# The first feed-forward products of each pair of weight panels, by seven half-block products in place of eight

## The diff under test

The two panels of a pair, the gate's and the gated half's, form a 2 by 2 matrix of blocks together with the two halves of the 1,024 input features: each block has 512 inputs by 128 outputs. The activations form a 2 by 2 matrix too, the input halves by two halves of 288 tokens. The product of the two is now formed by seven block products with sums of blocks in place of eight plain ones. The sums of x's blocks are made once per stage, while the stage before ends. The sums of the weights' blocks are made for every pair: `second_sums` and `third_sums` on VectorE. VectorE also forms the four remainders of a pair; only in the first pair of each part does GpSimd make sums and remainders (`first_pair`). ScalarE makes the upper parts and copies four half tiles within PSUM and out of it.

The 22 pairs of a stage now come in three parts of 8, 8 and 6. After each part its eight output tiles are formed over the part's 8 or 6 chunks and added to x, so that x is updated three times per stage. The division by the norm is applied to the gate before the activation, and for the gated half at the update of x. The upper part of u is copied by ScalarE rather than VectorE. Where a feed-forward stage follows a mixer or the embedding gate, those loops are written out and make the blocks of x chunk by chunk. A few small matmuls (`touch`) are added at the first pairs. Output projections still use `upper`, `lower` and `products`.

```diff
-FF_PARTS = [(0, 6), (6, 12), (12, 17), (17, 22)]
+PARTS = [(0, 8), (8, 16), (16, 22)]
+HT = T // 2
+HALVES = (slice(0, HT), slice(HT, T))
...
+            def first_lower(part, i):
+                s, g = part.slot(i), part.g0 + i
+                pool.wait_ge(g_hi, 4 * g + 1)
+                pool.tensor_tensor(wlo[:, s, :, :], raw[:, 2 * part.half(i), :, :], whi[:, s, :, :].bitcast(F32),
+                                   ALU.subtract).then_inc(first_lo, 1)
+
+            def first_pair(part):
+                g, h, rw = part.g0, 2 * part.half(0), raw_pair(part, 0)
+                first_lower(part, 0)
+                if part.q:
+                    pool.wait_ge(w_done, 7 * g)
+                for s in (h, h + 1):
+                    pool.wait_ge(raw_ready[s], part.loaded(0, s))
+                pool.tensor_tensor(flat_g(g2f, 0), rw[:, 0:4:3, :], rw[:, 2:3, :].to_broadcast([P, 2, 512]),
+                                   ALU.add).then_inc(first_sum, 1)
+                pool.wait_ge(first_sum, 4 * part.k + 1)
+                pool.tensor_scalar(flat_g(g2f, 0), flat_g(g2f, 0), -1.0, None, ALU.mult).then_inc(first_sum, 1)
+                pool.wait_ge(first_sum, 4 * part.k + 2)
+                pool.tensor_tensor(flat_g(g3f, 0)[:, 0, :], flat_g(g2f, 0)[:, 1, :], rw[:, 0, :],
+                                   ALU.subtract).then_inc(first_sum, 1)
+                pool.wait_ge(g_hi, 4 * g + 2)
+                pool.wait_ge(first_sum, 4 * part.k + 3)
+                pool.tensor_tensor(flat_g(g2l, 0), flat_g(g2f, 0), flat_g(g2h, 0).bitcast(F32), ALU.subtract).then_inc(first_lo, 1)
+                pool.tensor_tensor(flat_g(g3f, 0)[:, 1, :], rw[:, 1, :], flat_g(g3f, 0)[:, 0, :],
+                                   ALU.subtract).then_inc(first_sum, 1)
+                pool.wait_ge(g_hi, 4 * g + 3)
+                pool.wait_ge(first_sum, 4 * part.k + 4)
+                pool.tensor_tensor(flat_g(g3l, 0), flat_g(g3f, 0), flat_g(g3h, 0).bitcast(F32), ALU.subtract).then_inc(first_lo, 1)
+                pool.wait_ge(g_hi, 4 * g + 4)
+                pool.tensor_tensor(g4l[:, :, :].rearrange("p c m -> p (c m)"), rw[:, 3, :],
+                                   g4h[:, :, :].rearrange("p c m -> p (c m)").bitcast(F32), ALU.subtract).then_inc(first_lo, 1)
+
+            def ffn(f):
+                for part in PART[f]:
+                    first_pair(part)
+                    for k in range(8):
+                        lower(part.p + k, 0, part.n)
             for l in (0, 1):
...
+            def first_upper(part, i, free=None):
+                s, g, h = part.slot(i), part.g0 + i, 2 * part.half(i)
+                act.wait_ge(raw_ready[h], part.loaded(i, h))
+                if i < 2:
+                    act.wait_ge(panel_used, part.p - 1 + i if free is None else free)
+                else:
+                    act.wait_ge(w_done, 7 * (g - 2) + 4)
+                act.activation(whi[:, s, :, :], raw[:, h, :, :], ACT.Copy).then_inc(g_hi, 1)
+
+            def second_upper(part, i):
+                if i:
+                    act.wait_ge(g_sum, part.blocks(i, 1))
+                else:
+                    act.wait_ge(first_sum, 4 * part.k + 2)
+                act.activation(flat_g(g2h, i), flat_g(g2f, i), ACT.Copy).then_inc(g_hi, 1)
+
+            def third_upper(part, i):
+                if i:
+                    act.wait_ge(g_sum, part.blocks(i, 3))
+                else:
+                    act.wait_ge(first_sum, 4 * part.k + 4)
+                act.activation(flat_g(g3h, i), flat_g(g3f, i), ACT.Copy).then_inc(g_hi, 1)
+
+            def fourth_upper(part, i):
+                g, h = part.g0 + i, 2 * part.half(i) + 1
+                if i:
+                    act.wait_ge(raw_ready[h], part.loaded(i, h))
+                    act.wait_ge(w_done, 7 * g)
+                act.activation(blocks(g4h), raw_pair(part, i)[:, 3, :], ACT.Copy).then_inc(g_hi, 1)
+
+            def first_pair(part, free=None):
+                first_upper(part, 0, free)
+                second_upper(part, 0)
+                third_upper(part, 0)
+                fourth_upper(part, 0)
+
+            def copied(part, i, n, after, dst, src):
+                act.wait_ge(w_done, 7 * (part.g0 + i) + after)
+                act.activation(dst, src, ACT.Copy).then_inc(w_copied, 1)
+
+            def u_upper(part, i):
+                act.wait_ge(w_ub, part.g0 + i + 1)
+                act.activation(uh[:, i, :], ub[:, :], ACT.Copy).then_inc(uh_done, 1)
+
+            def ffn(f, norm, last_upper):
+                for part in PART[f]:
+                    for i in range(part.n):
+                        g, more = part.g0 + i, i + 1 < part.n
+                        A, C, B, D_ = [ps[:, part.bank(i) + k, 0:HT] for k in range(4)]
+                        if i:
+                            fourth_upper(part, i)
+                        copied(part, i, 1, 1, B, A)
+                        if i:
+                            u_upper(part, i - 1)
+                        if g:
+                            act.wait_ge(w_act, 2 * g - 1)
+                        copied(part, i, 2, 2, p5[:, :], D_)
+                        if more:
+                            first_upper(part, i + 1)
+                        else:
+                            act.wait_ge(w_done, 7 * (g - 1) + 4)
+                            upper(part.p, 0, part.n)
+                        copied(part, i, 3, 3, C, B)
+                        if more:
+                            second_upper(part, i + 1)
+                        if i == 0 and part.q == 0 and f:
+                            root(norm, D, bank=1)
+                        if more:
+                            third_upper(part, i + 1)
+                        copied(part, i, 4, 5, D_, B)
+                        if i == 0 and part.q == 0 and not f:
+                            root(norm, D, bank=1)
+                        act.wait_ge(w_act, 2 * g + 2)
+                        if g:
+                            act.wait_ge(w_ub, g)
+                        act.activation(sA[:, :], tA[:, :], ACT.Silu).then_inc(silu_done, 1)
+                    u_upper(part, part.n - 1)
+                    upper(part.p + 1, 0, part.n)
+                    for k in range(2, 8):
+                        upper(part.p + k, 0, part.n)
+                    if part.q < 2:
+                        first_pair(PART[f][part.q + 1])
+                    else:
+                        upper(part.p + 8, 0, last_upper)
+
...
+            def second_sums(part, i):
+                g, rw = part.g0 + i, raw_pair(part, i)
+                for s in (0, 1):
+                    s += 2 * part.half(i)
+                    dve.wait_ge(raw_ready[s], part.loaded(i, s))
+                if g > 1:
+                    dve.wait_ge(w_done, 7 * (g - 2) + 5)
+                dve.scalar_tensor_tensor(out=flat_g(g2f, i), in0=rw[:, 0:4:3, :], scalar=-1.0,
+                                         in1=rw[:, 2:3, :].to_broadcast([P, 2, 512]), op0=ALU.mult,
+                                         op1=ALU.subtract).then_inc(g_sum, 1)
+
+            def third_sums(part, i):
+                g, rw = part.g0 + i, raw_pair(part, i)
+                if g > 1:
+                    dve.wait_ge(w_done, 7 * (g - 2) + 6)
+                dve.wait_ge(g_sum, part.blocks(i, 1))
+                dve.tensor_tensor(flat_g(g3f, i)[:, 0, :], flat_g(g2f, i)[:, 1, :], rw[:, 0, :],
+                                  ALU.subtract).then_inc(g_sum, 1)
+                dve.wait_ge(g_sum, part.blocks(i, 2))
+                dve.tensor_tensor(flat_g(g3f, i)[:, 1, :], rw[:, 1, :], flat_g(g3f, i)[:, 0, :],
+                                  ALU.subtract).then_inc(g_sum, 1)
+
+            def first_lower(part, i):
+                s = part.slot(i)
+                dve.wait_ge(g_hi, 4 * (part.g0 + i) + 1)
+                dve.tensor_tensor(wlo[:, s, :, :], raw[:, 2 * part.half(i), :, :], whi[:, s, :, :].bitcast(F32),
+                                  ALU.subtract).then_inc(g_lo, 1)
+
+            def second_lower(part, i):
+                dve.wait_ge(g_hi, 4 * (part.g0 + i) + 2)
+                dve.tensor_tensor(flat_g(g2l, i), flat_g(g2f, i), flat_g(g2h, i).bitcast(F32), ALU.subtract).then_inc(g_lo, 1)
+
+            def third_lower(part, i):
+                dve.wait_ge(g_hi, 4 * (part.g0 + i) + 3)
+                dve.wait_ge(g_sum, part.blocks(i, 3))
+                dve.tensor_tensor(flat_g(g3l, i), flat_g(g3f, i), flat_g(g3h, i).bitcast(F32), ALU.subtract).then_inc(g_lo, 1)
+
+            def fourth_lower(part, i):
+                dve.wait_ge(g_hi, 4 * (part.g0 + i) + 4)
+                dve.tensor_tensor(blocks(g4l), raw_pair(part, i)[:, 3, :], blocks(g4h).bitcast(F32),
+                                  ALU.subtract).then_inc(g_lo, 1)
+
+            def gated(part, i):
+
+                g, b = part.g0 + i, part.bank(i)
+                dve.wait_ge(silu_done, g + 1)
```

(192 more changed lines are left out.)

452 lines of the change are left out of this document (282 added, 170 removed).

## The computation

```python
def rmsnorm(x, g):
    x32 = x.astype(jnp.float32)
    y = x32 * lax.rsqrt(jnp.mean(x32 * x32, axis=-1, keepdims=True) + NORM_EPS)
    return (y * g.astype(jnp.float32)).astype(x.dtype)

def swiglu(h, w_in, w_out):
    a, b = jnp.split(h @ w_in, 2, axis=-1)
    return (jax.nn.silu(a) * b) @ w_out

    for i in range(DEPTH):                       # 2 layers: MLA, then mLSTM
        for g in range(2):                       # 512 prompt tokens, 64 sample tokens
            x = x + 0.5 * swiglu(rmsnorm(x, g_ffa[i]), w_ffa_in[i], w_ffa_out[i])
            h = rmsnorm(x, g_mix[i])
            ...                                  # the mixer of the layer
            x = x + mix
            x = x + 0.5 * swiglu(rmsnorm(x, g_ffb[i]), w_ffb_in[i], w_ffb_out[i])
            gate = jax.nn.sigmoid(rmsnorm(x, g_ple[i]) @ w_ple_gate[i])
            x = x + gate * (ps[g][i] @ w_ple_proj[i])
```

## The kernel as it stood

| | before |
|---|---|
| time, median of 3 (us) | 2635.42 (2631.83 to 2636.64) |
| span of the profiled execution (us) | 2629.4 |
| PE busy | 2569.5 us, 98% |
| DVE busy | 1398.9 us, 53% |
| ACT busy | 673.1 us, 26% |
| POOL busy | 919.9 us, 35% |
| PE share of the chain that ended last | 92% |
| 50 to 330 us: PE / DVE / ACT / POOL busy of 280 us | 280.00 / 152.44 / 58.46 / 109.78 |
| mean DMA rate | 82 GB/s |

### One profiled run, no edit

One profiled execution on the slowest core, in us unless ns is written; L12 is line 12 of the kernel. 1 busy time (PEld: TensorE's weight loads), 2 busy tenths in 40 slices (PEclk: granted clock), 3 DMA queues, 4 the chain that ended last, 5 costly groups with the idle time before them and its releaser, 6 DMA issues.

```text
span 2629.4 us, 47578 instructions
## 1 busy us (share of the span) xinstructions
PE 2569.5 (98%) x18565; PEld 2454.6 (93%) x18565; DVE 1398.9 (53%) x1641; ACT 673.1 (26%) x1043; POOL 919.9 (35%) x528
## 2 busy tenths in 40 slices
PE   8999999999899999999998999999999999999998
PEld 7999999876788999999998999999987899999998
DVE  5555433887554755552366555434334675554336
ACT  3222112444333222221123222212133222221122
POOL 2343334112330434333333334343322334333342
PEclk9999999999999999999999999999999999999999
DMA  4222223223231232222222222223323332222221
GB/s 142 87 81 81 75 84 88 45 50 79 80 111 52 81 88 80 86 70 82 84 87 81 81 86 80 74 83 92 97 57 101 93 88 81 84 83 70 88 89 64
DMA packets 411262, 215.72 MB, mean 82 GB/s; under 512 B 40597, under 2 KB 408346, under 8 KB 411162
## 3 DMA queue, kind: packets, MB, share of 16 engines
q1 hardware_dynamic: 405158, 209.17, 27.9%
q10 hardware_dynamic: 2420, 3.37, 0.4%
q0 software_dynamic: 3584, 1.84, 0.4%
HBM read 206.57 MB, written 7.76 MB: 82 GB/s over the span
## 4 chain that ended last, share of the span: by engine, by line
PE 92%; DVE 5%; ACT 1%; issue 1%; DMA 0%; SPq 0%; DVEq 0%; ACTq 0%
PE ps L1972 27%; PE ps L1977 27%; PE ps L1974 27%; PE ps L899 2%; DVE st L517 1%; PE ps L813 1%; PE ps L775 1%; PE ps L764 1%; PE ps L1444 1%; PE ps L861 1%; PE ps L883 1%; PE ps L862 1%; PE ps L865 1%; PE ps L1456 1%; DVE PP L530 1%
## 5 line engine op out<-in xcount | busy, mean ns | idle before, releaser
L1622 POOL TENSOR_TENSOR wlo<-raw,whi 128x1024 fp32r<-128x1024 f32 (+3 forms) x383 | 830.9, 2170 | 1434.8 <-ACT whi L1662 1434.8
L1972 PE MATMUL ps<-xh,whi 128*128 128x320 f32 x3568 | 763.7, 295 | 8.0 <-DVE xl L1803 6.8
L1977 PE MATMUL ps<-xh,wlo 128*128 128x320 f32 x3568 | 760.6, 294 | 0.0
L1974 PE MATMUL ps<-xl,whi 128*128 128x320 f32 x3568 | 760.6, 294 | 0.0
L1662 ACT ACTIVATE whi<-raw 128x1024 fp32r<-128x1024 f32 (+3 forms) x383 | 366.4, 957 | 1485.2 <-PE ps L1977 1471.8
L1972 PEld LDWEIGHTS ps<-xh,whi 128*128 128x128 f32 x3568 | 546.3, 188 | 10.2 <-issue 4.8
L1977 PEld LDWEIGHTS ps<-xh,wlo 128*128 128x128 f32 x3568 | 546.6, 188 | 0.0
L1974 PEld LDWEIGHTS ps<-xl,whi 128*128 128x128 f32 x3568 | 544.9, 188 | 0.0
L1977 PE MATMUL ps<-uh,wlo 128*128 128x320 f32 (+1 forms) x1408 | 299.7, 294 | 0.0
L1974 PE MATMUL ps<-ul,whi 128*128 128x320 f32 (+1 forms) x1408 | 299.6, 294 | 0.0
L1972 PE MATMUL ps<-uh,whi 128*128 128x320 f32 (+1 forms) x1408 | 299.0, 293 | 0.0
(11 more groups left out here) (342 smaller groups left out, 2375.9 us busy)
## 6 DMA issues: line engine op xcount, KB each, us to landing
raw<-in_w_ffa_in SPq DMA_DIRECT2D x88, 512.0 KB
raw<-in_w_ffb_in SPq DMA_DIRECT2D x88, 512.0 KB
pages<-in_cache_ckv SPq DMA_DIRECT2D x128, 128.0 KB, 2.0
raw<-in_w_ffa_out SPq DMA_DIRECT2D x32, 384.0 KB
raw<-in_w_ffb_out SPq DMA_DIRECT2D x32, 384.0 KB
raw<-in_w_mlstm_in SPq DMA_DIRECT2D x24, 512.0 KB
raw<-in_w_ffa_out SPq DMA_DIRECT2D x32, 320.0 KB
raw<-in_w_ffb_out SPq DMA_DIRECT2D x32, 320.0 KB
```

What stands on the lines that cost most here:

```text
L1622: pool.tensor_tensor(lo[:, 0:n, :], raw[:, p % RAW, 0:n, :], hi[:, 0:n, :].bitcast(F32), ALU.subtract).then_inc(wlo_ready, 1)
L1972: mm(out[:, t], hi[:, n, :], xh_n[:, t], start=first and n == 0, stop=False)
L1974: mm(out[:, t], hi[:, n, :], xl_n[:, t], start=False, stop=False)
L1977: ins = mm(out[:, t], lo[:, n, :], xh_n[:, t], start=False, stop=end)
```

## Expected

TensorE was taken to bound the feed-forward parts before, VectorE's loop the steady pairs after. 2635 - 139 + 48 + 83 + 25 - 10 = 2642, put at 2645 us, range 2580 to 2690.

## On the chip

New time over old: 1.0395, so slower.

The kernel after takes 2738.11 us (median of 4, 2732.3 to 2743.89), the kernel before 2633.62 us on the same chip (2629.67 to 2636.64). The ratio is 1.0395, with a 95% interval of 1.0374 to 1.0417: the change makes the kernel 104 us slower. The forecast was 2645 us with a range up to 2690.

The account below looks back on a forecast made before the run.

Parts of the forecast that it names:

- The saving: Feed-forward pairs on TensorE: 84 matmuls in place of 96, 11.05 us in place of 12.6, 139 us less over 88 pairs.
- VectorE's loop: Steady pairs: VectorE's instructions and a wait close in about 11.8 us, over TensorE's 11.05; about 64 pairs, +48 us.
- The starts of the parts: First pair of each part: GpSimd's serial chain of 16.6 us leaves TensorE waiting 7 us, twelve parts, +83 us.
- The output tiles of the last part: Six-chunk output panels: 4.7 us each, VectorE needs about 5.7; four times about 6 us, +25 us with extra small matmuls.
- Taking 10 us off: Stage starts: part of the forecast waits existed before the change, so 10 us are subtracted.
- The strongest rival at the start: Rival set after the traces, at part starts: ScalarE or the blocks of x are as late as GpSimd; no chance given.
- The rival that the clock alone takes much: Rival set after the traces, at part starts: TensorE's lowered clock is a loss by itself; no size or chance given.

## Afterwards

### Why the kernel got slower, and why the prediction missed it

The main cause of the measured 104 us is the serial chain on GpSimd in the first pair of each of the twelve parts. Seven instructions one behind the other, of which five with 1,024 columns take 2.3 to 2.8 us each, last 16.6 us with two ScalarE copies between them, and TensorE, which sets the end, has work for only about 9 of them. With those instructions cut to an eighth of their columns, all waits and the amount of work of the other engines kept (so part of the sums and remainders of 12 pairs left out), the kernel took 2617.8 us in place of 2738.1 and was 0.6% faster than the kernel before. By the traces 111 of the 171 us that the starts of the parts cost went with it. Point by point:

- The saving was forecast at 139 us, from 12 matmuls fewer in each of 88 pairs, at the pace of before. By the traces it is 128 us. The matmuls of 288 columns start 0.1328 us apart, those of 320 and 256 columns before did 0.1311 to 0.1317, so a pair takes 11.16 us and not 11.05.
- VectorE's loop (eleven instructions and a wait for ScalarE, put at 11.8 us) was to outlast TensorE's 11.05 us and to cost 48 us. That was wrong. The loop turns in 11.16 us, TensorE's own pace, and costs nothing. The eleven instructions take 9.4 us of it and not 10.2, since the next one starts 1.13 us after one of 1.22 us. The wait of 1.8 us for ScalarE does not lengthen the loop: ScalarE's copy in front of that upper part itself waits for one of TensorE's products.
- The starts of the parts were put at 7 us each, 83 us in all; they cost 171 us. This is the term that failed most. The mechanism and the wait of a start within a stage were right: 7.2 us measured. The size failed in two ways. A start within a stage also loses 3.1 us in slow matmuls, so it costs 10.3 us; with GpSimd's instructions short in these eight the kernel took 77 us less. And the four starts of a stage are not like the others: 12 to 19 us of waits and 5 to 8 us of slow matmuls stand there, 86 us in all, as GpSimd's chain, the blocks of x and ScalarE's other work come together. With GpSimd short there too, these four parts took 30 us less and the kernel 43.
- The output tiles of the last part were right in kind and near in size. VectorE was put at 5.7 us per tile and needs 6.2 to 7.0; these tiles hold 29 us of waits and slow matmuls, against 25 forecast. All output tiles take 38 us more than before, the rest by a slower pace of the matmuls that nothing was forecast for.
- Taking 10 us off, because such waits existed before, was about right for the pairs (8 us). But no term stood for the stretches outside the feed-forward stages, and they are 40 us longer. 8 of them lie before the first pair, whose first matmul comes at 27.9 us where the kernel before had it at 19.9. 18 of them went when the part of six pairs came first instead of last, so they come from VectorE's lag in the last output tiles; what the other 14 are is open. With that order alone the kernel took 2704.9 us, 33 less.

So the error of 93 us hides larger ones. By the sums over the traces VectorE's loop was 48 us too many; too few were 88 us at the starts (171 for 83), 13 for the output tiles (38 for 25), 42 for what lies outside the stages, less what existed before (40 - 8 where -10 stood), and 11 for the smaller saving. That makes 106, over the forecast's sum of 2642 us; the spans of the two profiled executions, from which it is taken, differ by 8 us more than the medians do. That the loop's 48 us took up half of what was missing is luck. The strongest rival at the start, that ScalarE or VectorE would be as late as GpSimd once GpSimd is fast, fell for six of the eight starts within a stage (no wait left) and holds for 1 to 2 us in the two of the last stage and for part of the loss in the four stage starts. The rival that the clock alone takes much fell too. With filler matmuls in the waits the clock stayed at 1.00, and a start within a stage got 1.5 us shorter, not 3.1: a faster second product only waits longer for GpSimd's third remainder. The fillers' whole effect, 6 us in the median, is within the intervals.

Two rules of the Trainium skill bear on this. "GPSIMD Engine Reference", section "Engine selection", puts GpSimd at about half VectorE's speed for elementwise work with two inputs, and near line rate with one. The trace agrees on the first (2.42 to 2.67 us on average against VectorE's 1.22 for 1,024 columns) and not on the second: the negation, with one input, took 2.80 us on average, more than any other of the chain. "TensorE: Matmul & The Clock Gate", section "HAM oscillation", tells of matmuls that start at the half clock after each wait for a DMA. Here it is a wait for GpSimd, and the trace agrees (0.24 us apart after 5.27 us of standing, 0.13 before).

What stays open: with both losses taken away (GpSimd short in all twelve starts, the part of six pairs first) the kernel took 2579.8 us, 55 us less than the kernel before, not 128. Of the rest, the traces show 47 us more than before at the starts, nearly all of it in the first parts of the four stages, 10 in the output tiles and 18 outside the stages. In the first stage one wait of over 10 us ends with a ScalarE copy that comes behind five squares of the input rows, about 6 us; that these set it is read from the trace. Which of the blocks of x, the upper parts and the root set the others was not isolated by a run. Nor was a form tried that keeps all the work and puts the first pair's sums on VectorE or earlier in time.

### What to carry to other kernels

A saving in a steady loop is paid for at the loop's starts: count how often the pipeline has to be filled, and lay the fill's dependent chain, engine by engine, against the work that the bounding engine still has at that moment. Here 16.6 us of chain met 9 us of work in eight starts, and four more starts, behind another stage, were worse. Where a side engine has a fixed amount of work per tile, put the tiles that give it the least time where it has the least to do: swapping the order of a short and a long part alone gave 33 us.

### What the runs showed of the hardware

- GpSimd's one-input multiply by -1 over 1,024 float32 columns took 2.80 us on average (12 times, 2.769 to 2.862), more than its two-input sum (2.49 us). Subtractions of the same width took 2.42 to 2.67 us on average.
- VectorE's instructions overlap a little: behind an instruction of 1.22 us the next starts 1.13 to 1.14 us later when nothing is to be waited for.
- The low clock costs less than it lasts. With the fillers the mean granted clock of the run rose from 0.963 to 0.982, which would be 52 us of full-speed time (0.019 times 2742), and the profiled span fell by 13 us: much of the low clock lies in waits, where nothing is slowed.
- A VectorE instruction that falls together with a GpSimd subtraction ends 0.3 to 0.6 us behind it, seven times out of seven in the last output tiles of the first stage (2.31 us in place of 0.76 in the lines above).
- Fp32r matmuls of 288 columns start 0.1328 us apart in a steady stretch; those of 320 and 256 columns in turn, 288 on average, 0.1311 to 0.1317 in the kernel before and 0.1333 in the kernel after.
